# States of both directions kept ahead of the sweep, decay put into the transposed keys, transposes on TensorE

### What does this kernel compute?

```python
def mlstm_bidirectional(q, k, v, gates, init_f, init_b, return_h):
    h_f, st_f = mlstm_scan(q, k, v, li_f, lf_f, init_f, return_h)
    h_b, st_b = mlstm_scan(flip(q), flip(k), flip(v), flip(li_b), flip(lf_b), init_b, return_h)
    return h_f + flip(h_b), st_f, st_b
...
    hc = modulate(rmsnorm(ctx, norm_mix), csh_a, csc_a)       # context: gives keys, values and start states
    hx = modulate(rmsnorm(x, norm_mix), sh_a, sc_a)
    qm, km, vm, om, gates_x, qa, ka, va = project_tokens(hx, ...)   # w_in, centred conv of width 3 on q and k
    hm, _, _ = mlstm_bidirectional(qm, km, vm, gates_x, st_f, st_b, True)
    y_m = mlstm_merge(hm, om, mlstm_norm)
    y_a = window_attention(apply_rope(qa) * attn_scale, apply_rope(ka), va, ka_c, va_c, attn_sink)
    x = x + g_a * (concat([y_m, y_a]) @ w_out)
    x = x + g_f * conv_glu(modulate(rmsnorm(x, norm_ffn), sh_f, sc_f), w_up, ffn_conv_w, ffn_conv_b, w_down)
    return rmsnorm(x, final_norm)
```

### What was edited?

Rotated keys (groups of up to four tiles), rotated queries, the attention output and the mLSTM output are transposed by TensorE into PSUM and copied out (the first three by ScalarE, the last by VectorE); no transposing DMA is left. The sweep goes from the first tile to the last; the backward chain runs before it and its states are kept, and the forward chain has 16 buffers of its own in place of two, so that it can run ahead of the outputs. The decay weights multiply the transposed keys as VectorE copies them out of PSUM (before: the values, on GpSimd, or for the backward chain the same weighted values that hb uses). Rows of x are scaled by VectorE in place of ScalarE. The weights of the attention queries, of half the mLSTM projections and of the later adaLN parts are loaded after 6, 9 and 12 tiles of x. All stage strings are new, and tiles 10 to 15 of the attention use other buffers, so that early sweep work may lie beside them.

```diff
-CH = [(1, 1), (0, 1)] + [(ti, 0) for ti in range(NTT - 1)]
+CH = [(0, 0), (1, 0), (1, 1), (0, 1)] + [(ti, 1) for ti in range(NTT - 1, NCT, -1)]
+KRG = [[2, 3, 4, 5], [6, 7, 8, 9], [0, 1], [10, 11, 12, 13], [14, 15, 16, 17]]
+KR_OF = {ti: gi for gi, tis in enumerate(KRG) for ti in tis}
...
+TLEFT = 10
+LEFT = (0, 1, 5, 6)
...
-    v=range(NTT),
+    v=[0, 1] + list(range(NTT - 1, 1, -1)),
...
+    krt=range(len(KRG)),
+    qrt=range(NT),
+    yt=range(NT),
+    ymt=list(SWEEP),
...
-    bkt=range(NT - 1, 0, -1),
-    S=range(NT - 1, -1, -1),
-    hf=range(NT - 1, -1, -1),
-    hb=range(NT - 1, -1, -1),
-    bst=range(NT - 1, 0, -1),
-    out=[(T, h) for T in range(NT - 1, -1, -1) for h in range(2)],
-    n=range(NT - 1, -1, -1),
-    nx=range(NT - 1, -1, -1),
-    tr2=[(T, b) for T in range(NT - 2, -1, -2) for b in range(2)],
-    up=[(c, g) for g in range(NG - 1, -1, -1) for c in range(NPRE)] + [(c, g) for c in range(NPRE, 19) for g in range(NG)]
+    bkt=range(NT - 1),
+    S=range(NT),
+    hf=range(NT),
+    hb=range(NT),
+    bst=range(NT - 1),
+    out=[(T, h) for T in range(NT) for h in range(2)],
...
+    c0f = [Cbf[:]] + [hxT[:, 0:4, 129 * t:129 * t + 129] for t in range(NT - 1)]
...
-                w.wait_ge(d_krb[krb_no[kblk] % 2], 16 * (krb_no[kblk] // 2 + 1))
-                w.wait_ge(d_qrb[T % 2], 16 * (T // 2 + 1))
+                w.wait_ge(a_kc, KR_OF[kblk] + 1)
+                w.wait_ge(a_qc, T + 1)
...
+            elif kind == "krt":
+                b = single((kind, i), a_kc, n)
+                for ti in KRG[i]:
+                    if ti < NCT:
+                        w.wait_ge(v_krope, NO["kvg"][ti])
+                    else:
+                        w.wait_ge(g_krope, kr_no[ti])
+                w.wait_ge(v_cst, 1)
+                for s, ti in enumerate(KRG[i]):
+                    ins = e.transpose(psb(b)[:, s * 128:(s + 1) * 128], krb[kr_buf(ti)][:], identb[:])
...
+            elif kind == "ymt":
+                b = single((kind, i), v_ymc, n)
+                w.wait_ge(a_y, n)
+                for s in range(4):
+                    ins = e.transpose(psb(b)[:, s * 128:(s + 1) * 128], ytm[:, s * 128:(s + 1) * 128], identb[:])
+                ins.then_inc(p_ymt, 1)
...
-                w.wait_ge(g_vw, n)
+                v_wait(w, CH[i][0])
                 for h in range(4):
-                    ins = e.matmul(hcol(b, h), ktm[i % 2][:, h, :], vwb[i % 2][:, h, :], start=True, stop=True)
+                    ins = e.matmul(hcol(b, h), ktm[i % 2][:, h, :], v1[CH[i][0]][:, h, :], start=True, stop=True)
                 ins.then_inc(p_st, 1)
...
             elif kind == "hf":
                 b = double((kind, i), a_hs, n)
-                w.wait_ge(a_c0, c0_no[CH.index((i + 1, 0))])
+                if i == 0:
+                    w.wait_ge(a_c0, c0_no[CH.index((1, 0))])
+                else:
+                    w.wait_ge(a_cb, NO["bst"][i - 1])
                 w.wait_ge(g_vwf, n)
                 w.wait_ge(v_S, NO["S"][i])
                 for h in range(4):
                     e.matmul(hcol(b, h), sTm[(n - 1) % 2][:, 0, h, :], vwc[2 + (n - 1) % 2][:, h, :], start=True, stop=False)
-                    ins = e.matmul(hcol(b, h), qT[:, h, q_of(i)], c0[i][:, h, :], start=False, stop=True)
+                    ins = e.matmul(hcol(b, h), qT[:, h, q_of(i)], c0f[i][:, h, :], start=False, stop=True)
                 ins.then_inc(p_hf, 1)
             elif kind == "hb":
                 b = double((kind, i), v_hb, n)
-                cb = Cbf if n % 2 else Cbx
-                if n == 1:
-                    w.wait_ge(a_c0, 1)
-                else:
-                    w.wait_ge(a_cb, n - 1)
+                w.wait_ge(a_c0, c0_no[CH.index((i + 3, 1) if i < NT - 1 else (0, 1))])
                 w.wait_ge(g_vwb, n)
                 w.wait_ge(v_S, NO["S"][i])
                 for h in range(4):
                     e.matmul(hcol(b, h), sTm[(n - 1) % 2][:, 1, h, :], vwc[(n - 1) % 2][:, h, :], start=True, stop=False)
-                    ins = e.matmul(hcol(b, h), qT[:, h, q_of(i)], cb[:, h, :], start=False, stop=True)
+                    ins = e.matmul(hcol(b, h), qT[:, h, q_of(i)], c0[i][:, h, :], start=False, stop=True)
                 ins.then_inc(p_hb, 1)
             elif kind == "bst":
                 b = double((kind, i), v_bst, n)
-                w.wait_ge(a_kb, n)
-                w.wait_ge(g_vwb, n)
+                w.wait_ge(v_kb, n)
+                v_wait(w, i + NCT)
                 for h in range(4):
-                    ins = e.matmul(hcol(b, h), ktmb[(n - 1) % 2][:, h, :], vwc[(n - 1) % 2][:, h, :], start=True, stop=True)
+                    ins = e.matmul(hcol(b, h), ktmb[(n - 1) % 2][:, h, :], v1[i + NCT][:, h, :], start=True, stop=True)
                 ins.then_inc(p_bst, 1)
...
-            elif stage == "xn":
-                n = NO["x"][i]
-                w.wait_ge(g_pow, n)
-                e.activation(xnb[(n - 1) % 8][:], xbuf[(n - 1) % 3][:], AF.Copy, scale=stat[:, 1, i:i + 1]).then_inc(a_xn, 1)
...
+            elif stage == "kc":
+                tis = KRG[i]
+                w.wait_ge(p_krt, i + 1)
+                e.copy(kaT[:, tis[0] * 128:(tis[-1] + 1) * 128], psb(bank_of[("krt", i)])[:, 0:len(tis) * 128]).then_inc(a_kc, 1)
+            elif stage == "qc":
+                w.wait_ge(p_qrt, i + 1)
+                if 8 <= i <= 11:
+                    w.wait_ge(p_conv, max(NO["conv"][(11 - i, g)] for g in range(NG)))
+                e.copy(ya[i][:].rearrange("p g t -> p (g t)"), psb(bank_of[("qrt", i)])[:, 0:512]).then_inc(a_qc, 1)
+            elif stage == "yc":
+                w.wait_ge(p_yt, i + 1)
+                e.copy(ya[i][:].rearrange("p g t -> p (g t)"), psb(bank_of[("yt", i)])[:, 0:512]).then_inc(a_yc, 1)
...
-            elif stage == "kb":
-                n = NO["bkt"][i]
-                w.wait_ge(p_st, len(CH))
-                if n > 2:
-                    w.wait_ge(p_bst, n - 2)
-                w.wait_ge(p_bkt, n)
-                e.copy(ktmb[(n - 1) % 2][:], psb(bank_of[("bkt", i)])[:, 0:512].rearrange("p (h d) -> p h d", h=4)).then_inc(a_kb, 1)
...
-                w.wait_ge(v_tmpc, 2)
-                if n > 1:
-                    w.wait_ge(p_hb, n - 1)
+                hx_dead(w)
                 w.wait_ge(g_bdec, n)
-                e.copy(Cbx[:] if n % 2 else Cbf[:], Cst[:, 1, :, :]).then_inc(a_cb, 1)
+                e.copy(c0f[i + 1], Cst[:, 0, :, :]).then_inc(a_cb, 1)
...
+            elif stage == "xn":
+                n = NO["x"][i]
+                w.wait_ge(a_sq, n)
+                w.wait_ge(g_pow, n)
+                e.tensor_scalar(xnb[(n - 1) % 8][:], xbuf[(n - 1) % 3][:], stat[:, 1, i:i + 1], None, ALU.mult).then_inc(v_xn, 1)
...
-                e.tensor_copy(ktm[i % 2][:], psb(bank_of[("kt", i)])[:, 0:512].rearrange("p (h d) -> p h d", h=4)).then_inc(v_kt, 1)
+                ti, d_ = CH[i]
+                e.tensor_tensor(ktm[i % 2][:], psb(bank_of[("kt", i)])[:, 0:512].rearrange("p (h d) -> p h d", h=4),
+                                gd[:, 1, ti, d_, :].unsqueeze(2).to_broadcast([128, 4, 128]), ALU.mult).then_inc(v_kt, 1)
+            elif stage == "kb":
+                n = NO["bkt"][i]
+                w.wait_ge(p_v, NCT)
+                w.wait_ge(v_tmpc, 2)
+                w.wait_ge(a_gd, 4)
+                if n > 2:
+                    w.wait_ge(p_bst, n - 2)
+                w.wait_ge(p_bkt, n)
+                e.tensor_tensor(ktmb[(n - 1) % 2][:], psb(bank_of[("bkt", i)])[:, 0:512].rearrange("p (h d) -> p h d", h=4),
...
+            elif stage == "ymc":
+                n = NO["ymt"][i]
+                if n == 2:
+                    w.wait_ge(p_pv, TLEFT)
+                if n > 3:
+                    w.wait_ge(p_out, NO["out"][(i - 3, 1)])
+                w.wait_ge(p_ymt, n)
+                e.tensor_copy(ymT[(n - 1) % 3][:].rearrange("p k t -> p (k t)"), psb(bank_of[("ymt", i)])[:, 0:512]).then_inc(v_ymc, 1)
...
-        for j in range(4, 6):
-            e.dma_start(out=wq[j][:], in_=wqk_d[j]).then_inc(wq_in(j)[0], 16)
-        e.dma_start(out=wqa[:], in_=wqa_d.rearrange("k p n -> p k n")).then_inc(d_wqa, 16)
-        for j in range(6, 8):
...
+            elif stage == "l_wqa":
+                w.wait_ge(v_xn, 6)
+                e.dma_start(out=wqa[:], in_=wqa_d.rearrange("k p n -> p k n")).then_inc(d_wqa, 16)
             elif stage == "l_wq":
-                w.wait_ge(p_ada, 2)
+                w.wait_ge(v_xn, 9)
                 for j in range(4):
                     e.dma_start(out=wq[j][:], in_=wqk_d[j]).then_inc(wq_in(j)[0], 16)
             elif stage == "l_ada":
                 q, qu = QUARTERS[i]
+                w.wait_ge(v_xn, 12)
...
-            elif stage == "vw":
-                n = NO["st"][i]
-                ti, d_ = CH[i]
-                w.wait_ge(p_v, NCT)
-                if n > 2:
-                    w.wait_ge(p_st, n - 2)
-                w.wait_ge(a_gd, 4)
```

(62 more changed lines are left out.)

263 lines of the change are left out of this document (146 added, 117 removed).

### What does the profiler show before the change?

How to read it: one execution, slowest core, us unless ns; L and a number is a source line. 1 busy time by engine, 2 the same in 40 slices (tenths; PEclk the granted TensorE clock), 3 DMA queues, 4 the chain that set the end, 5 groups by cost and what they waited for, 6 DMA issues and landing times.

```text
span 941.5 us, 17656 instructions; the slowest of 8 cores (924.9 to 941.5 us)
## 1 busy us (share of the span) xinstructions
PE 822.3 (87%) x5658; PEld 449.1 (48%) x5658; DVE 594.6 (63%) x1180; ACT 469.9 (50%) x826; POOL 365.1 (39%) x450
## 2 busy tenths in 40 slices
PE   0164998989999955887999999999999999999996
PEld 0133545555554434554555554555545554455552
DVE  0032496878766777888866565556655566566676
ACT  0453664777867545898876420333302342223563
POOL 4132384658534547878640070033000150001334
PEclk9997898999999985999999999999999999999998
DMA  9999536469680154333467310162201431000223
GB/s 134 206 201 166 149 81 85 52 75 106 84 99 13 31 104 94 98 82 87 110 117 127 63 27 1 24 112 32 36 1 23 79 56 24 1 1 12 90 113 157
DMA packets 67850, 74.24 MB, mean 79 GB/s; under 512 B 32176, under 2 KB 51632, under 8 KB 67760
## 3 DMA queue, kind: packets, MB, share of 16 engines
q0 software_dynamic: 29696, 37.79, 28.3%
q1 hardware_dynamic: 38064, 35.32, 15.2%
HBM read 95.60 MB, written 8.39 MB: 110 GB/s over the span
## 4 chain that ended last, share of the span: by engine, by line
PE 74%; DMA 10%; DVE 5%; issue 4%; ACT 4%; POOL 2%; SPq 1%; POOLq 0%; DVEq 0%; ACTq 0%
PE pp L538 51%; PE pp L735 16%; DMA xbuf<-x 3%; PE pp L616 2%; PE pp L629 2%; DMA wada<-w_ada 2%; DMA ropet<-rope 1%; DMA xbuf<-ctx 1%; DMA adst<-w_ada 1%; ACT pT L849 1%; DMA kaT<-krb 1%; DVE sTm L1164 1%; PE pp L558 1%; DVE wout L1111 1%; DVE x L1203 1%
## 5 line engine op out<-in xcount | busy, mean ns | idle before, releaser
L538 PE MATMUL pp<-hxT,wub 128*128 128x410 bf16 (+3 forms) x1760 | 318.0, 337 | 3.0 <-ACT hxT L942 1.1
L538 PEld LDWEIGHTS pp<-hxT,wub 128*128 128x128 bf16 x1760 | 169.9, 98 | 144.1 <-issue 12.2
L962 ACT ACTIVATE fac<-pp,ffcw 128x410 f32<-128x410 f32 (+1 forms) x110 | 75.6, 688 | 161.1 <-PE pp L538 159.7
L1230 DVE SCALAR_TENSOR_TENSOR fac<-pp,ffcw,fac 128x410 f32<-128x410 f32 (+2 forms) x110 | 70.7, 643 | 108.3 <-ACT fac L962 108.1
L969 ACT ACTIVATE fac<-fac 128x410 f32<-128x410 f32 (+1 forms) x110 | 59.5, 543 | 111.7 <-DVE fac L1241 111.4
L1261 DVE TENSOR_TENSOR x<-pp,x 128x512 f32<-128x512 f32 x128 | 87.5, 687 | 37.9 <-PE pp L735 37.5
L735 PE MATMUL pp<-wdb,qT 128*128 128x512 bf16 x384 | 103.8, 379 | 0.0
L1374 POOL DMA_DIRECT2D wub<-w_up x22 | 12.3, 563 | 200.4 <-PE pp L538 193.5
L735 PE MATMUL pp<-wdb,kT 128*128 128x512 bf16 x320 | 89.9, 379 | 0.0
L849 ACT ACTIVATE pT<-pp 128x1024 bf16<-128x1024 f32 x78 | 77.2, 1025 | 19.6 <-PE pp L616 19.3
L1241 DVE SCALAR_TENSOR_TENSOR fac<-pp,ffcw,fac 128x410 f32<-128x410 f32 (+1 forms) x110 | 70.0, 637 | 1.4
(11 more groups left out here) (190 smaller groups left out, 1403.0 us busy)
## 6 DMA issues: line engine op xcount, KB each, us to landing
wub<-w_up POOLq DMA_DIRECT2D x22, 512.0 KB, 5.2
adst<-w_ada POOLq DMA_DIRECT2D x16, 512.0 KB, 8.5
xbuf<-x SPq DMA_DIRECT2D x16, 512.0 KB, 10.1
x<-x SPq DMA_DIRECT2D x16, 512.0 KB, 3.7
out<-x SPq DMA_DIRECT2D x16, 512.0 KB, 2.6
wdb<-w_down POOLq DMA_DIRECT2D x22, 256.0 KB, 6.5
wada<-w_ada POOLq DMA_DIRECT2D x8, 512.0 KB, 18.6
wq<-w_qk POOLq DMA_DIRECT2D x8, 256.0 KB, 45.4
```

The source lines that it names most:

```text
L538: ins = e.matmul(ps1(b)[:, c0_:c0_ + n], lhs(k), rhs(k), start=(k == 0), stop=(k == KC - 1))
L962: e.activation(fac[f][:, 0:o1 - o0], ps1(bank_of[("upa", i)])[:, o0 - i0:o1 - i0], AF.Identity, bias=ffcw[:, c, 3:4], scale=ffcw[:, c, 1:2 ...
L1230: e.scalar_tensor_tensor(ac[:, s:m], ps1(bank_of[("upa", i)])[:, o0 - i0 - 1 + s:o1 - i0 - 1], ffcw[:, c, 0:1], ac[:, s:m], ALU.mult, ALU. ...
```

### How long did it take before?

| engine | busy us | share of the span |
|---|---|---|
| TensorE (PE) | 822.3 | 87% |
| VectorE (DVE) | 594.6 | 63% |
| ScalarE (ACT) | 469.9 | 50% |
| GpSimd (POOL) | 365.1 | 39% |

### What was predicted before the run?

TensorE was taken to bound the kernel, busy for 822 of 941.5 us, with only gaps to win. Head -24, sweep -12, 100 to 350 us -8, transposes +14 sum to -30 us: 910 us, range 894 to 930.

### Did it help?

New time over old: 1.0392, so slower.

The changed kernel takes 974.47 us (median of 4 runs, 973.18 to 982.21) against 939.68 us for the kernel before, measured beside it on the same chip: a ratio of 1.0392, 95% interval 1.0334 to 1.0450. It is slower by 35 us, where 30 us less had been forecast.

The account below looks back on a forecast made before the run.

Parts of the forecast that it names:

- TensorE as the bound, and the mixer left alone: Whole kernel: TensorE busy 822 of 941.5 us, without a gap from 500 to 850 us, a part the change leaves alone.
- The added transposes, forecast at +14 us: TensorE: 210 more transposes take 14 us, priced from 128 of the present kind in 8.5 us.
- The head, forecast at -24 us: Up to 100 us: no queue wait for rotated keys, x ahead of weights, scaling on VectorE; 24 of 62.6 us idle won.
- 100 to 350 us, forecast at -8 us: Stretch between head and sweep, 22.1 us idle: 8 us won by better spread weighting and copies.
- weighting and copies are spread better: Reason given for the 8 us to be won from 100 to 350 us.
- The attention tail stays bound by the exponentials: From 100 to 350 us: the attention tail keeps its limit, the exponentials, beside the 8 us counted as won.
- The sweep, forecast at -12 us: 350 to 450 us: state chain and transposing DMA's round trip go; 12 of 23.6 us idle won.
- The round trip of the transposing DMA: In the sweep, 350 to 450 us: 4.6 us that go with the change.
- The warning that VectorE would become the limit: Sweep: VectorE, already busy 81.7 of 100 us, gets some 31 operations of about 0.5 us and becomes the limit.
- The strongest way to the other side, 944 us: VectorE and ScalarE copies pace both stretches; only the head's first 10 us won, 14 us transposes added; slower given 0.08.

### Why was the prediction wrong?

The forecast was 910 us, the kernel took 974.47 (939.68 before). The main cause: the idle time of TensorE that was to pay for the new work was not won, and part of the work slowed down. On cores with complete traces TensorE is idle for 119.2 us before and 123.8 after, where 44 us less had been counted on; its work rose by 13.6 us, and 10.8 us more go to the half clock. That is the 29.0 us between the two spans (941.5 and 970.5). By place, 22.6 of them lie in the tail, the stretch between the last projection and the first output of the sweep, which lasts 22.2 us before and 44.8 after: 10.1 us are work that lay elsewhere before, 8.0 the half clock, 4.5 idle time.

- **TensorE as the bound, and the mixer left alone: right.** The stretch behind the last output projection takes 455.1 us before and 451.9 after.
- **The added transposes, forecast at +14 us from 128 transposes in 8.5 us: right.** Counted at the granted clock TensorE's work grew from 800.5 to 814.1 us. But putting the transposing DMAs back is no gain: the changed kernel then took 992.83 us, 18 more. And 210 needless transposes in the kernel before cost 7 us (946.40 us). What they cost in the new order with nothing in their place was not measured.
- **The head, forecast at -24 us: wrong.** Up to 100 us the idle time went from 62.6 to 57.5 us. The forecast took the key transpose and ScalarE's scaling of x for the reason of TensorE's 27.0 us wait for normalised x. The wait stayed at 23.8 us with both gone. 17.0 us of it (16.3 after) are the wait for the first tiles of x, whose load is issued only at 20.8 us (20.4 after), with no transpose ahead of it. The wait of 20.9 us for the first adaLN weights stayed, as forecast (20.4). So 37.9 of the 62.6 us lay where the change touches nothing but the scaling of those tiles itself (1.16 us before, 0.76 after), and the forecast took nearly all of the rest. Behind the first tiles a tile of x still takes 9.6 us from issue to landing (median; 10.8 before), with the same three buffers in turn; that this holds up the rest of the head is read from the chain, and no run tests it. The last tile of x was scaled 8.6 us earlier (119.1 against 127.7 us on the slowest cores), but the last projection ended 10.6 us later.
- **100 to 350 us, forecast at -8 us: wrong, and the largest failure.** That "weighting and copies are spread better" said nothing about the order. From 100 us to the last projection TensorE idles for 22.9 us in place of 11.6, and behind that comes the longer tail: from 100 us to the first output of the sweep it takes 278.4 us in place of 245.2. In the kernel before attention and projections are mixed: from 200 to 323 us TensorE is idle for 3.4 of 123 us. In the new order a third of the scores, in place of a sixth, is left when no projection is, and the granted clock there is 0.68. The kernel before with the attention of its tiles 10 to 15 held back in the same way took 957.34 us, 17.9 more, with a tail of 49.8 us at 0.68: one feature of the order, in the kernel before, costs about half of what the whole change does.
- **"The attention tail stays bound by the exponentials": wrong.** With half of the exponentials of the last six tiles left out the changed kernel took 970.9 us, and the tail was 3.6 us shorter for 10.3 us less of ScalarE. It is a chain of scores, exponential, mask and product, under which the output weights are loaded and scaled. With those six tiles moved forward the tail was still 26.7 us, the projections ended 30.0 us later, and the kernel took 987.48 us.
- **The sweep, forecast at -12 us: mis-sized.** Its idle time fell by 6.1 us (27.2 to 21.1), but its length only by 1.0 (141.2 to 140.2): TensorE is busy there for 5.2 us more. The round trip of the transposing DMA, 4.6 us in the forecast, had made TensorE wait for 3.1 us in all. The warning that VectorE would become the limit fits, though no run tests it: it is busy for 118.0 of 140.2 us (115.3 of 141.2 before), and TensorE's waits for its sums and state updates grew from 5.3 to 13.1 us. With 13.3 us of new copies it is only 2.7 us busier, since six scalings of output weights, 7.5 us, and some other work moved from the sweep into the tail.
- **The half clock: not in the sum at all.** In parts of both traces TensorE's clock is granted at half its rate. With busy time there counted half, TensorE loses 32.6 us to it, 21.8 before. The Trainium skill, page "TensorE: Matmul & The Clock Gate", section "Part 1: The HAM clock gate", says that the throttled clock is the default and that activity releases it. This trace agrees: the granted clock is 1.00 from 250 us to the last projection, where TensorE is busy for 79.3 of 83.6 us, and 0.68, a mean of full and half, in the tail behind it, where it is busy for 32.6 of 44.8.
- **The strongest way to the other side, 944 us: right that the gaps are hardly won, too small.** It won 10 us in the head, let the other gaps stay as they were and added the transposes. That gaps could grow by a new order, and that work could slow down, was not in it. Its reason, that VectorE's and ScalarE's new copies set the pace, was not tested.

What stays open: why attention mixed with projections costs so much more in the new arrangement than in the old. Shortening the late adaLN loads of the changed kernel changed nothing clear of noise (973.13 us), attention of three tiles moved forward gave 987.06 us, and these two with ten earlier value projections 1005.43 us. The moved orders were set by hand and are no proof that no order with these parts is faster. 17.9 us are shown to come with the late attention in the kernel before; that it costs as much inside the changed kernel is not shown, since moving it forward again there made the kernel slower. The rest of the 35 us is located, 10.6 us of it up to the last projection, but was not undone by an experiment. Untested by themselves are the later loads of the query and projection weights, the place of the output weights' scaling in VectorE's list, and the turned sweep.

### What carries over to other kernels?

When a change rewrites the order of the stages, lay the two orders side by side before adding up what each part saves: which long chain of small operations has dense work beside it, and which is now alone. An idle gap is won only if something that can fill it moves there; read from the trace which part of a wait the change can reach at all (here 17.0 of 27.0 us belonged to the first tiles, which the change hardly touches). Price work in a sparse stretch at the half clock, and look at what a tail covers before shortening it: here it hid the load and scaling of the output weights, and with no attention in it it still took 26.7 us.

### What did the runs show that was not expected?

- The same 5658 matmuls are 800.5 us of work counted at the granted clock in the kernel before and in the changed kernel with its transposing DMAs put back, but 822.3 and 837.3 us of busy time: the 15 us between them are time at the half clock.
- 210 needless transposes cost 35 ns each in time where the stages stayed in place, though the record of a transpose takes 219 ns: records overlap, and 128 transposes of that length in the kernel before keep TensorE busy for 8.5 us, 66 ns each.
- Cutting 14 of the 16 adaLN loads of the changed kernel to an eighth changed the time by 1.4 us, less than the noise, though three of these loads stand on its chain with 7 to 9 us each.
